# An encoder of two layers on one core: normalisation vectors spread by TensorE between the layers, wide projection units, finer last weight pieces

## The diff under test

The gain and bias of normalisations 1 and 2 are loaded as four rows of 4 KB, and a matmul of a row of ones with each of them writes it to all partitions. For normalisation 1 the gain is copied to SBUF and the bias stays in PSUM banks 6 and 7; pooling therefore waits for both tiles. For normalisation 2 all is copied to SBUF. Six of the twelve projection units become three wide pairs: 512 columns and half of the rows of the product's inner dimension each. Projection 1 moves ahead of the gate and bias matmuls. The pieces of two more of layer 1's last matrices are halved, the first loads are laid out contiguously and in another order, nine warming matmuls replace fourteen, and two filler matmuls are added in the routing.

```diff
@@ pieces_of
-        elif layer == 1 and matrix >= TURN_UNITS // MATRIX_UNITS - 3:
-            units = 2 if matrix == TURN_UNITS // MATRIX_UNITS - 3 else 1
+        elif layer == 1 and matrix >= TURN_UNITS // MATRIX_UNITS - 5:
+            units = 2 if matrix <= TURN_UNITS // MATRIX_UNITS - 3 else 1
@@ SyncE, start
-            sp.dma_start(w_lr, A["w_lr"]).then_inc(w_lr_in, 16)
...
-                sp.dma_start(x_stage[:, 4 * h:4 * h + 4, :], A["x_T"][:, 4 * h:4 * h + 4, :]).then_inc(xT_in[h], 16)
-                sp.dma_start(ring[:, MIX_SLOT[0], half], A["w_in_units"][0][:, half]).then_inc(w0_landed, 16)
+                sp.dma_start(x_stage[:, 4 * h:4 * h + 4, :], A["x_T"][h]).then_inc(xT_in[h], 16)
+                if h == 0:
+                    sp.dma_start(w_lr, A["w_lr"]).then_inc(w_lr_in, 16)
+                sp.dma_start(ring[:, MIX_SLOT[0], half], A["w0_halves"][h]).then_inc(w0_landed, 16)
@@ SyncE, between the layers
+            for at, (a, layer, which) in enumerate((("ln_g", 0, 1), ("ln_b", 0, 1), ("ln_g", 1, 0), ("ln_b", 1, 0))):
+                sp.dma_start(norm_rows[32 * at:32 * at + 1, :], A[a][layer, which].unsqueeze(0)).then_inc(rows_in, 16)
...
-            load_norm(1)
...
-            load_norm(2)
@@ TensorE, mixer
-            for _ in range(14):
+            for _ in range(9):
                 mm(bank[6][:, 0:P], warm, warm, start=True, stop=True)
...
+            def project_wide(first, half):
+                u = first + half
+                pe.wait_ge(w_low, u + 1)
+                w_parts = [slot_r[slot][:, :].rearrange("p (k n) -> p k n", k=4) for slot in (high_slot(u), MIX_SLOT[u])]
+                for t in range(NT):
+                    if half == 0:
+                        pe.wait_ge(proj_ready, u - 1 + t)
+                    for k in range(4):
+                        last = mm_split(bank[t][:, :], [x[:, 4 * half + k, P * t:P * (t + 1)] for x in (xT_r, xT_low_r)],
+                                        [w[:, k, :] for w in w_parts], half == 0 and k == 0, half == 1 and k == 3)
+                    if half == 1 and t == 0:
+                        last.then_inc(wide_psum, 1)
+                last.then_inc(unit_used, 1)
+
             project_first()
+            project(1)
             pe.wait_ge(lr_ready, 1)
...
             mm(bank[7][0:4, :], rel_in, bucket_sb, start=True, stop=True).then_inc(bias_row_psum, 1)
-            project(1)
-            project(2)
+            project_wide(2, 0)
...
-            project(3)
+            project_wide(2, 1)
...
-            project(4)
+            project_wide(4, 0)
...
-            project(5)
+            project_wide(4, 1)
...
-            project(10)
+            project_wide(10, 0)
...
-            project(11)
+            project_wide(10, 1)
@@ TensorE, routing and between the layers
+                keep_busy(bank[7], 2)
                 gather(first)
...
+            def spread_norm(n):
+                for h in range(2):
+                    for b in range(2):
+                        row = slice(32 * (2 * n + b), 32 * (2 * n + b) + 1)
+                        last = mm(bank[4 + 2 * b + h][:, :], ones[row, :], norm_rows[row, HALF * h:HALF * (h + 1)], start=True, stop=True)
+                last.then_inc(spread_psum, 1)
+
             turns0 = route_and_run(0, 0)
+            pe.wait_ge(rows_in, 64)
+            spread_norm(0)
             pe.wait_ge(landed[SLOT_WINDOWS], between_landed(SLOT_WINDOWS, turns0))
+            pe.wait_ge(x_ready, 2 * NT)
             for s in range(NT):
-                pe.wait_ge(x_ready, NT + s + 1)
...
                 last.then_inc(mixed, 1)
+                if t == 0:
+                    spread_norm(1)
             pe.wait_ge(mixed, 2 * NT)
             pe.sem_inc(unit_used, 1)
+            pe.wait_ge(spread_ready, 6)
             route_and_run(1, turns0)
@@ ScalarE
+            def copy_wide(n, dst):
+                for t in range(NT):
+                    act.wait_ge(*((wide_psum, n + 1), (unit_used, WIDE[n] + 2))[t])
+                    copy(dst[:, t, :], bank[t][:, :]).then_inc(proj_ready, 1)
...
             turns0 = route_and_run(0, 0)
+            act.wait_ge(spread_psum, 1)
+            for h in range(2):
+                copy(norm_par[2][:, 0, HALF * h:HALF * (h + 1)], bank[4 + h][:, :]).then_inc(spread_ready, 1)
             deviations(1, range(NT))
...
+            act.wait_ge(spread_psum, 2)
+            for b in range(2):
+                for h in range(2):
+                    copy(norm_par[2][:, b, HALF * h:HALF * (h + 1)], bank[4 + 2 * b + h][:, :]).then_inc(spread_ready, 1)
             route_and_run(1, turns0)
@@ VectorE, layer_norm
-                dve.wait_ge(norm_in[i], 32)
+                if i in (1, 2):
+                    dve.wait_ge(spread_ready, (2, 6)[i - 1])
+                else:
+                    dve.wait_ge(norm_in[i], 32)
+
+                def vector(b, cols):
+                    if i == 1:
+                        return bank[6 + cols.start // HALF][:, :] if b else norm_par[2][:, 0, cols]
+                    return norm_par[i][:, b, cols]
...
-                    parts = 2 if i == 2 * DEPTH - 1 else 1
+                    parts = 2 if i in (1, 3) else 1
```

More of the change, by code:

```diff
@@ L79 @@
 C_DQ, C_DK, C_DV = 1568, 2080, 2592
-W_IN_COLS = (C_GQ, C_GK, C_GV, C_GV + 256, C_GG, C_GG + 256, C_DQ, C_DQ + 256,
-             C_DK, C_DK + 256, C_DV, C_DV + 256)
+W_IN_COLS = (C_GQ, C_GK, C_GV, C_GV, C_GG, C_GG, C_DQ, C_DQ + 256,
+             C_DK, C_DK + 256, C_DV, C_DV)
+WIDE = (2, 4, 10)
 def moe_slot(layer, j):
@@ L229, in laid_out, with in_unit @@
     w_in, w_out = np.asarray(inputs["w_in"])[0], np.asarray(inputs["w_out_mix"])[0]
+    def in_unit(u):
+        for first in WIDE:
+            if u in (first, first + 1):
+                return by_partition(w_in[HALF * (u - first):HALF * (u - first + 1), W_IN_COLS[u]:W_IN_COLS[u] + 512]).reshape(P, UNIT)
+        return by_partition(w_in[:, W_IN_COLS[u]:W_IN_COLS[u] + 256]).reshape(P, UNIT)
     gate, gate_b = np.asarray(inputs["w_gla_gate"])[0], np.asarray(inputs["b_gla_gate"])[0]
@@ L235, in laid_out @@
     return {
-        "x_T": by_partition(np.asarray(inputs["x"])[0].T),
+        "x_T": np.stack([by_partition(half) for half in np.split(np.asarray(inputs["x"])[0].T, 2)]),
+        "w0_halves": np.stack([by_partition(half).reshape(P, UNIT // 2) for half in np.split(w_in[:, W_IN_COLS[0]:W_IN_COLS[0] + 256], 2)]),
         "w_lr": by_partition(w_in[:, C_LR:C_LR + 2 * GATE_RANK]),
-        "w_in_units": np.stack([by_partition(w_in[:, col:col + 256]).reshape(P, UNIT) for col in W_IN_COLS]),
+        "w_in_units": np.stack([in_unit(u) for u in range(W_IN_UNITS)]),
         "w_out_units": np.stack([by_partition(w_out[2 * P * n:2 * P * (n + 1)]).reshape(P, UNIT) for n in range(W_OUT_UNITS)]),
@@ L278, in build @@
         norm_par = [ring[:, slot, :].rearrange("p (b n) -> p b n", b=2) for slot in NORM_SLOT]
+        norm_rows = ring[:, SLOT_NORM1, 0:D]
         small = sb("small", [P, SMALL])
@@ L379, in build @@
         x_high, x_low = sem("x_high"), sem("x_low")
+        wide_psum = sem("wide_psum")
         w0_high, w0_low = sem("w0_high"), sem("w0_low")
@@ L384, in build @@
         norm_in, scale_in = [sem(f"norm{i}_in") for i in range(4)], sem("scale_in")
+        rows_in, spread_psum, spread_ready = sem("rows_in"), sem("spread_psum"), sem("spread_ready")
         y_out = sem("y_out")
@@ L635, in project @@
                     pe.wait_ge(proj_ready, u - 1)
-                parts = [slot_r[slot][:, :].rearrange("p (k n) -> p k n", k=KD) for slot in (high_slot(u), MIX_SLOT[u])]
-                dst = bank[u % 2]
-                columns = W_IN_COLS[u] in (C_GQ, C_GK, C_DQ, C_DQ + 256, C_DK, C_DK + 256)
+                w_parts = [slot_r[slot][:, :].rearrange("p (k n) -> p k n", k=KD) for slot in (high_slot(u), MIX_SLOT[u])]
+                x_parts = (xT_r, xT_low_r)
                 for m in range(2):
                     for k in range(KD):
[L641 to L645, removed]
+                        last = mm_split(bank[u % 2][:, TOKENS * m:TOKENS * (m + 1)], [w[:, k, P * m:P * (m + 1)] for w in w_parts],
+                                        [x[:, k, :] for x in x_parts], k == 0, k == KD - 1)
+                last.then_inc(unit_used, 1)
[11 more added lines that the diff above has]
+                        last.then_inc(wide_psum, 1)
                 last.then_inc(unit_used, 1)
             project_first()
+            project(1)
             pe.wait_ge(lr_ready, 1)
@@ L1044, in _ @@
             high_part(2)
[L1046 to L1049, removed]
+            places = {0: gla_qT, 1: gla_kT, 6: diff_qT[:, 0:2, :], 7: diff_qT[:, 2:4, :], 8: diff_kT[:, 0:2, :], 9: diff_kT[:, 2:4, :]}
             def copy_projection(u):
@@ L1070, in _ @@
             high_part(4)
-            copy_projection(2)
             high_part(5)
-            copy_projection(3)
+            copy_wide(0, gla_v)
             high_part(6)
@@ L1082, in _ @@
```

(16 more changed lines are left out.)

## The program it belongs to

```python
def reference(x, ...):                      # x: 1 x 256 tokens x 1024
    for layer in range(2):
        if layer % 2 == 0:                  # layer 0: gated linear attention + differential attention
            h = x @ w_in[i]                 # 1024 -> gq, gk, gv, gg, lowrank, dq, dk, dv
            ...
            mix = concat([o_gla, o_diff]) @ w_out_mix[i]
        else:                               # layer 1: mean pooling over windows, a linear map per group
            mix = pool_mixer(x, w_pool[j], pool_scale[j])
        x = layer_norm(ALPHA * x + mix, ln_g[layer, 0], ln_b[layer, 0])
        ffn = grouped_moe(x, w_router, router_bias, w_gate[layer], w_up[layer], w_down[layer])
        x = layer_norm(ALPHA * x + ffn, ln_g[layer, 1], ln_b[layer, 1])
    return x
```

## The kernel as it stood

| what | value |
|---|---|
| time, median of three | 1084.82 us (1083.26 to 1085.27) |
| the profiled execution: its own time, its span | 1085.28 us, 1083.4 us |
| TensorE matmul busy, VectorE, ScalarE | 95%, 23%, 14% of the span |
| DMA traffic | 433.16 MB, mean 400 GB/s |
| mixer and first routing | 0 to 165 us |
| experts of layer 0 | 165 to 596 us |
| between the layers, with the second routing | 596 to 636.6 us |
| experts of layer 1 | 636.6 to 1072 us |
| one expert in TensorE's chain where it waits for nothing | 26.2 us |
| last three waits for a gate matrix end at | 898.5, 956.8 and 1015.1 us |
| one broadcast of a normalisation vector | 512 KB |
| ScalarE copy of 128x512 from PSUM, mean | 0.60 us |
| projection matmul of 256 columns, of 512 | 0.12 us, 0.23 us |

### One profiled run, no edit

One profiled execution on the slowest core, in us unless ns is written; L12 is line 12 of the kernel. 1 busy time (PEld: TensorE's weight loads), 2 busy tenths in 40 slices (PEclk: granted clock), 3 DMA queues, 4 the chain that ended last, 5 costly groups with the idle time before them and its releaser, 6 DMA issues.

```text
span 1083.4 us, 12470 instructions
## 1 busy us (share of the span) xinstructions
PE 1031.3 (95%) x5270; PEld 461.3 (43%) x5270; DVE 254.4 (23%) x548; ACT 149.1 (14%) x272; POOL 7.5 (1%) x18
## 2 busy tenths in 40 slices
PE   9999989999999999999999699999999999999995
PEld 7998664333333333333333553333333333333331
DVE  4657751111111111111111731111111111111114
ACT  5646421000000000000001220000000000000001
POOL 1000000000000000000000000000000000000000
PEclk9999999999999999999999899999999999999998
DMA  9858787999999999999999999999999999999993
GB/s 340 281 190 323 293 369 309 416 431 429 435 430 428 429 435 430 426 436 430 427 434 420 432 429 429 434 429 430 436 426 433 429 433 428 433 435 426 430 419 141
DMA packets 24089, 433.16 MB, mean 400 GB/s; under 512 B 3452, under 2 KB 3852, under 8 KB 7261
## 3 DMA queue, kind: packets, MB, share of 16 engines
q1 hardware_dynamic: 22316, 428.99, 93.3%
q0 software_dynamic: 1712, 3.29, 1.3%
HBM read 430.17 MB, written 2.10 MB: 399 GB/s over the span
## 4 chain that ended last, share of the span: by engine, by line
PE 69%; DMA 22%; DVE 5%; issue 2%; ACT 1%; DVEq 0%; SPq 0%; another core or an unknown queue 0%
PE bank L881 46%; DMA ring<-w_gate_dram 22%; PE bank L895 5%; PE bank L861 4%; PE bank L580 4%; PE bank L598 2%; PE bank L600 2%; PE bank L599 2%; DVE slot_r L1239 1%; PE bank L1002 1%; DMA ring<-x_T_dram 1%; DVE small L1425 1%; PE bank L625 1%; DVE x_sb L1431 1%; DVE x_sb L1439 1%
## 5 line engine op out<-in xcount | busy, mean ns | idle before, releaser
L881 PE MATMUL bank<-ring,arena 128*64 128x512 f32 x2048 | 455.2, 596 | 19.1 <-DMA ring<-w_gate_dram 14.6
L881 PEld LDWEIGHTS bank<-ring,arena 128*64 128x64 f32 x2048 | 146.1, 137 | 317.9 <-issue 307.1
L881 PE MATMUL bank<-ring,xT 128*64 128x512 f32 x1024 | 226.8, 595 | 0.4 <-DMA ring<-w_down_dram 0.4
L1539 DVE TENSOR_TENSOR xT<-xT,bank 128x512 f32<-128x512 f32 x32 | 22.0, 688 | 475.1 <-PE bank L881 475.1
L881 PEld LDWEIGHTS bank<-ring,xT 128*64 128x64 f32 x1024 | 71.1, 137 | 133.3 <-issue 127.7
L1198 ACT ACTIVATE xT<-bank 128x512 f32<-128x512 f32 x32 | 19.1, 597 | 485.0 <-PE bank L881 485.0
L1545 DVE COPY xT<-bank 128x512 f32<-128x512 f32 x32 | 22.1, 692 | 213.5 <-PE bank L881 213.5
L895 PE MATMUL bank<-xT 64*128 64x512 f32 x256 | 65.3, 629 | 1.8 <-DVE xT L1545 1.8
L861 PE MATMUL bank<-x_sb,arena 128*64 128x512 f32 x272 | 66.0, 605 | 1.0 <-DVE arena L1494 1.0
L1018 ACT ACTIVATE arena<-bank 128x512 f32<-128x512 f32 (+1 forms) x38 | 21.4, 562 | 274.1 <-PE bank L861 271.3
L895 PEld LDWEIGHTS bank<-xT 64*128 64x128 f32 x256 | 22.8, 193 | 45.4 <-issue 24.0
(11 more groups left out here) (187 smaller groups left out, 622.6 us busy)
## 6 DMA issues: line engine op xcount, KB each, us to landing
ring<-w_down_dram SPq DMA_DIRECT2D x29, 4096.0 KB, 38.1
ring<-w_gate_dram SPq DMA_DIRECT2D x28, 4096.0 KB, 35.7
ring<-w_up_dram SPq DMA_DIRECT2D x28, 4096.0 KB, 39.1
ring<-w_gate_dram SPq DMA_DIRECT2D x6, 2048.0 KB, 12.0
ring<-w_in_units_dram SPq DMA_DIRECT2D x11, 1024.0 KB, 21.4
ring<-w_up_dram SPq DMA_DIRECT2D x4, 2048.0 KB, 10.6
ring<-w_down_dram SPq DMA_DIRECT2D x4, 2048.0 KB, 10.6
ring<-w_up_dram SPq DMA_DIRECT2D x8, 1024.0 KB, 31.3
```

Source lines behind the costliest of these rows:

```text
L881: last = mm(dst[SLOTS * h:SLOTS * (h + 1), :], lhs[:, k % 4, SLOTS * (k // 4):SLOTS * (k // 4 + 1)], fours(weight, h) if columns else weig ...
```

## Forecast, written ahead of the run

DMA paces the expert stages, so mixer changes and delays beyond the ring's slack move the end. About 7 us later between the layers, mixer plus 2, finer last pieces minus 0.7: sum plus 8, 1092.5 us, range 1082 to 1099.

## Timing with the edit

The edit cost 1.2% of the run time.

The changed kernel takes 1096.75 us (median of four runs, 1096.32 to 1099.26) against 1084.3 us (median of four) for the kernel before; the ratio is 1.0119, with a 95% interval of 1.0107 to 1.0131. It is slower by about 12.4 us. The profiled execution has a span of 1097.5 us.

What follows compares the result with a forecast made beforehand.

Steps and rivals of the forecast that it cites:

- The DMA paces the expert stages: Both expert stages: DMA runs at about 430 GB/s and share 1.00, so it paces the end.
- Four broadcasts fewer are worth 4.9 us of DMA: Between the layers: four 512 KB broadcasts removed, 2.1 MB, worth 4.9 us only if the ring does not fill first.
- The second normalisation starts about 12 us late because the spread stands where TensorE leaves its loop: After layer 0's last scatter: VectorE waits for TensorE's loop exit, four matmuls (2 us) and two copies (1.2 us).
- The strongest way to a faster kernel: Before the second normalisation: 7.9 us is not loop exit, slack hides the spread, 4.9 us remain: 1081; faster 0.17.
- Layer 1's experts start 18 us late: Between the layers: about 12 us before the second normalisation, 4 more ahead of the third; experts about 18 us late.
- Some 13 us of that lie beyond the ring's slack, and the end comes about 7 us later: Before layer 1's experts: of 18 us delay some 13 exceed the slack; the end comes out about 7 us later.
- the ring's slack: Layer 1's weight prefetch, 24 MB ring: TensorE may start some 9 us later, some 4 once loads start 4.9 us earlier.
- TensorE's faster rate per expert: Layer 1's experts: TensorE needs 26.2 us per expert against 29.3 for the DMA.
- The mixer loses 2 us: Mixer: wide units save about 1.5 us, TensorE stalls about 3 us on the bias copy; net plus 2.
- The bias row's copy: Mixer: VectorE's copy, ahead of unit 2's low part, moves from 22.3 to about 27; TensorE stalls about 3 us.
- The 1.5 us that the wide units were to save: Mixer projections: the wide units save about 1.5 us.
- The finer last pieces win 0.7 us: Layer 1's last matrices, at the end: finer last pieces give minus 0.7 us.

## Looking back

### Why the direction was right and the size too small

The main cause of the loss is that VectorE's second normalisation now waits for TensorE, which needs 7.3 us to get out of its loop over expert rounds before it can spread the gain and bias (write them to all partitions by matmuls). When TensorE ran its one round of layer 0 without that loop, and nothing else was changed, the kernel took 1087.85 us instead of 1096.75: 8.9 of the 12.4 us were gone. With the vectors of that one normalisation loaded by broadcast DMA again, and pooling back to starting on the first tile, it took 1083.78, about the time of the kernel before (ratio 0.9996, 0.9986 to 1.0006).

**The DMA paces the expert stages.** This held. The share was 1.00 at 430 to 433 GB/s before and after, and the time follows the DMA's idle time: without the loop 8.6 us of idle time instead of 17.5, and 8.9 us less in all.

**Four broadcasts fewer are worth 4.9 us of DMA.** For half of it this was seen: with normalisation 2 alone spread by TensorE the kernel was 2.6 us faster than with both loaded by broadcast, where the sum has 2.4. In the changed kernel the gain was covered by the larger idle time.

**The second normalisation starts about 12 us late because the spread stands where TensorE leaves its loop.** This held in size and cause: 12.4 us late, counted from layer 0's last scatter. Of these, 7.3 are the way out of the loop, 3.8 the spread and 1.1 the copies. The forecast had 7.9, 2 and 1.2, so a shorter exit hid part of the longer spread. The spread took 3.8 because the granted clock had fallen in the idle time (0.50 over 605 to 610 us); run at once after the scatter, at a clock of 1.00, it took 2.0. The strongest way to a faster kernel, that this idle time is something else than the loop's exit, is refuted by the run without the loop, where it is gone.

**Layer 1's experts start 18 us late.** Measured 18.9 (61.8 us after the last scatter instead of 42.9): 12.4 from the second normalisation, 1.3 because pooling now waits for both tiles, 1.4 because pooling itself took 6.81 us instead of 5.40 (granted clock 0.50 over 620 to 625 us), 4.0 from the second spread and its copies, as forecast, and 0.2 won back behind them.

**Some 13 us of that lie beyond the ring's slack, and the end comes about 7 us later.** This is the step that was mis-sized. The slack is how much later TensorE may first give slots back before the DMA has filled the ring and stops. The DMA idled 17.5 us, 4.5 more than forecast, and the two spreads together cost 10.3 us net (1096.75 - 1086.41, the time with both normalisations loaded by broadcast again) instead of 7. The forecast's own terms, 13 us idle less 4.9 us of loads that are gone, give 8 and not 7.

The landings show the rest. In the kernel before, the load that fills the ring landed at 654.1 us and the next one was issued at 643.74. A load issued into an idle queue landed after 12.1 to 12.2 us in the changed kernel, where loads back to back take 9.7 each (4.19 MB at 433 GB/s), so a restart costs 2.4 us and the slack was 654.1 - 643.74 - 2.4 = 8.0 us; the forecast had 9. The loads came 6.0 us earlier in the changed kernel, not 4.9 (20 slots landed 44.7 us after the last scatter instead of 50.7). TensorE first gave slots back 18.9 us later. That leaves 18.9 - (8.0 - 6.0) = 16.9 us of idle DMA, against 17.5 by the DMA's share. So the delay, the slack and the earlier loads were each off by about 1 us, all in the same direction; the forecast's own three terms, 18 - (9 - 4.9), give 14 where it wrote 13.

The forecast also had one pause of the DMA where there were two. From about 636 us it ran dry because slots 0 to 3, which the normalisation vectors, the pooling windows and the pooling weights occupy, come free only with the third normalisation (issue at 644.79); then from 656 us until the first matrix was used (issue at 665.60). By the order of the queue the first pause adds nothing to the end, since the load at 665.60 waits for that matrix in any case; no run separates the two. TensorE's faster rate per expert (26.2 us against 29.3 for the DMA) won nothing back for the DMA, whose share was already 1.01 from 700 to 800 us.

**The mixer loses 2 us.** In the four kernels that keep the changed mixer as it is, the first normalisation began 3.0 to 4.3 us later than in the kernel before and layer 0's experts 1.5 to 2.8, so the size was right. The bias row's copy moved from 22.3 to 26.7 us and TensorE stalled 3.0 us, as forecast. But the copy is not the only cause of a stall there: with projection 1 put back behind the bias matmul the copy came at 21.5 us, and TensorE still stalled 3.0 us, now for ScalarE's copy of unit 1; the kernel took 2.9 us less, a size known only roughly. What the forecast had not seen is the clock: over 18 to 36 us it was 0.81 where the kernel before had 0.91, and for more than half of the first wide unit the matmuls came every 0.43 us instead of 0.23. With projection 1 put back it was 0.91 again. The forecast had not seen either that layer 0's first gather took 1.94 us instead of 3.51, with a granted clock of 1.00 over 160 to 165 us instead of 0.71. The two new filler matmuls ahead of the gather may have kept the clock up; no run takes them out alone. The 1.5 us that the wide units were to save stand in no run by themselves.

**The finer last pieces win 0.7 us.** From the end of the last wait for a gate matrix to the last normalisation it was 56.7 us and is 55.4, so 1.3 us. With both broadcasts put back, mixer and pieces together cost 2.0 us (1086.41 against 1084.43), where the sum had 1.3.

### What to carry to other kernels

Before work is moved to an engine that seems idle, look at what that engine does in that place: an idle row put down to "issue" can be the engine's own way through its program, and it becomes everybody's wait once another engine depends on it. Where a prefetch hides a stage, its slack is a budget: read it from when the next load was issued and when the DMA would run dry, and count every microsecond beyond it in full where the DMA paces what follows. Work that other engines wait for is badly placed right behind a long loop: taking the loop away gave 8.9 us here. Placing the work ahead of the loop's end was not run.

### What the runs showed of the hardware

Leaving the loop over rounds, with three rounds not taken, cost TensorE 6.7 to 7.9 us in the five kernels that kept it, and nothing measurable without it. ScalarE, whose part of the loop is much shorter, loaded the table for its next line behind the same loop 1.6 us after its last copy in it. The Trainium skill, page "Advanced Engine Details and Errata", section "Control Flow Timing", puts a compare-and-branch at about 108 ns and an always-taken branch at about 51 ns; three rounds at one of each would be 0.5 us (an estimate from that page). The 6.7 to 7.9 us measured are far more, and the measurement decides: something beside the branches takes the time. In the stretch from 593 to 607 us the trace shows two packets and 0.03 MB of instruction transfers in the kernel before and in the changed one, and none without the loop. The Trainium skill, same page, section "ISA Cache", gives the instruction cache lines of 16 KB, and the trace agrees: each of these packets has 16 KB. The line of the changed kernel (packets, MB, share of 16 engines):

```profile
q8 instruction: 2, 0.03, 0.9%
```

Only one of the two lies in TensorE's idle time (at 601.1 us; idle from 598.6 to 605.9); the other comes 0.8 us after its end. So code was loaded there, while the weights kept the DMA at a share of 1.00. Whether this loading is what takes the 7.3 us, no run isolates; it stays open.
